# SSD groups normalised one by one, early branch products in an open PSUM bank, and four narrow units moved into the heads

**Profiler page.** One profiled execution on the slowest core, in us unless ns is written; L12 is line 12 of the kernel. 1 busy time (PEld: TensorE's weight loads), 2 busy tenths in 40 slices (PEclk: granted clock), 3 DMA queues, 4 the chain that ended last, 5 costly groups with the idle time before them and its releaser, 6 DMA issues.

```text
span 1094.4 us, 28263 instructions; the slowest of 8 cores (1087.0 to 1094.4 us)
## 1 busy us (share of the span) xinstructions
PE 930.7 (85%) x12337; PEld 612.7 (56%) x12337; DVE 463.4 (42%) x1196; ACT 276.9 (25%) x660; POOL 159.1 (15%) x234
## 2 busy tenths in 40 slices
PE   1889999999999999999999999986676647766665
PEld 0557777777777777777666767673345432222221
DVE  5255545554555555555433422230001445534432
ACT  5334334333333333333113202040000101100001
POOL 0021211112222221110100000000000033332310
PEclk9999999999999999999999999996556665555555
DMA  9978777887788778887676799999999989999996
GB/s 290 337 136 230 232 218 207 224 218 209 209 227 232 212 217 227 225 238 211 176 203 173 225 301 318 340 287 343 321 326 338 323 261 340 343 340 333 340 342 235
DMA packets 69658, 287.53 MB, mean 263 GB/s; under 512 B 7968, under 2 KB 8032, under 8 KB 61216
## 3 DMA queue, kind: packets, MB, share of 16 engines
q1 hardware_dynamic: 58896, 214.46, 63.7%
q0 software_dynamic: 10464, 71.05, 21.9%
q10 hardware_dynamic: 176, 0.23, 0.1%
HBM read 285.34 MB, written 0.36 MB: 261 GB/s over the span
## 4 chain that ended last, share of the span: by engine, by line
PE 64%; DMA 28%; DVE 4%; issue 3%; ACT 2%; SPq 0%; POOL 0%; POOLq 0%; ACTq 0%; DVEq 0%
PE ps_low L428 20%; PE ps_high L428 20%; DMA ring<-w_stream 12%; DMA ring<-up,arena 12%; PE ps_low L476 10%; PE ps_high L435 4%; DMA arena<-down,arena 2%; PE ps_low L435 1%; DMA arena<-const 1%; PE ps_high L799 1%; PE ps_low L806 1%; PE ps_low L576 1%; DVE arena L1340 1%; PE ps_low L502 1%; PE ps_low L583 1%
## 5 line engine op out<-in xcount | busy, mean ns | idle before, releaser
L476 PE MATMUL ps_low<-ring,arena 128*32 128x128 f32 (+1 forms) x4416 | 212.8, 320 | 46.4 <-DMA ring<-w_stream 42.5
L428 PE MATMUL ps_high<-arena,ring 128*64 128x272 f32 x1728 | 232.7, 397 | 5.3 <-DVE arena L1130 5.3
L428 PE MATMUL ps_low<-arena,ring 128*64 128x272 f32 x1664 | 213.4, 400 | 0.0
L476 PEld LDWEIGHTS ps_low<-ring,arena 128*32 128x32 f32 (+1 forms) x4416 | 142.7, 124 | 101.6 <-DMA ring<-w_stream 61.5
L428 PEld LDWEIGHTS ps_high<-arena,ring 128*64 128x64 f32 x1728 | 126.5, 138 | 49.8 <-DVE arena L1130 6.1
L428 PEld LDWEIGHTS ps_low<-arena,ring 128*64 128x64 f32 x1664 | 119.7, 139 | 55.3 <-issue 6.7
L1637 DVE SCALAR_TENSOR_TENSOR arena<-arena,ps_high 128x2048 f32<-128x2048 f32 x32 | 73.2, 2288 | 98.8 <-PE ps_high L799 98.8
L806 PE MATMUL ps_low<-ring,arena 128*32 128x512 f32 x256 | 61.9, 1058 | 52.3 <-DMA ring<-up,arena 49.7
L1715 POOL DMA_INDIRECT arena<-down,arena x32 | 30.2, 942 | 440.8 <-DVE arena L1598 354.0
L1178 DVE SCALAR_TENSOR_TENSOR arena<-arena 128x272 f32<-128x272 f32 (+1 forms) x216 | 90.3, 445 | 3.8
L799 PE MATMUL ps_high<-hf_hl,token_of 64*128 64x512 f32 x128 | 66.3, 667 | 8.6 <-DVE arena L1637 8.5
(11 more groups left out here) (265 smaller groups left out, 1011.1 us busy)
## 6 DMA issues: line engine op xcount, KB each, us to landing
ring<-w_stream SPq DMA_DIRECT2D x402, 512.0 KB, 7.8
arena<-gcs_scratch POOLq DMA_DIRECT2D x16, 192.0 KB, 8.4
arena<-xT SPq DMA_DIRECT2D x4, 544.0 KB, 7.6
arena<-const SPq DMA_DIRECT2D x1, 1024.0 KB, 14.6
arena<-gcs_scratch POOLq DMA_DIRECT2D x1, 512.0 KB, 17.4
arena<-down,arena POOLq DMA_INDIRECT x32, 32.3
ring<-up,arena POOLq DMA_INDIRECT x32, 34.0
arena<-xT POOLq DMA_DIRECT2D x1, 256.0 KB, 10.5
```

The lines of the kernel that those rows point to most:

```text
L428: last = mm(out[g, :], lhsT[:, g], rhs, start=start, stop=stop)
L476: last = mm(out[j * width:(j + 1) * width, 0:cols], tokens, ring[:, half % RING, at:at + cols], start=(part == 0), stop=(part == KT - 1))
```

**Starting point.**

- median of 3 runs: 1095.96 us (1095.76 to 1097.87)
- the profiled execution: 1096.26 us, span of its slowest core 1094.4 us
- spans of the 8 cores: 1087.0 to 1094.4 us
- PE busy, PEld busy: 930.7 us (85%), 612.7 us (56%)
- DVE, ACT, POOL busy: 463.4, 276.9, 159.1 us
- weight stream (queue 1): 214.46 MB, 63.7% of 16 engines' span
- gathers (queue 0): 71.05 MB, 21.9%
- HBM read over the span: 261 GB/s

**Computes.**

```python
def _group_rmsnorm(y, w):                       # 4 groups of 512 columns
    yg = _rms(y.reshape(shp[:-1] + (SSD_GROUPS, shp[-1] // SSD_GROUPS)))
    return yg.reshape(shp) * w

y = _ssd_chunked(xs, dt, A, bs, cs) + ssd_D[:, None] * xs
y_ssd = _group_rmsnorm(y * jax.nn.silu(z), ssd_norm_w)
...
o = _gated_delta_chunked(q, k, v, g, beta)      # 16 heads
y_gdn = _rmsnorm(o, gdn_norm_w) * jax.nn.silu(gate)
m = sigmoid(gate_ssd) * (y_ssd @ w_branch_ssd) + sigmoid(gate_gdn) * (y_gdn @ w_branch_gdn)
h = h + m @ w_out
h = h + peer(rmsnorm(h))                        # queries, top 16 of 16384 experts per head, 8 heads
return rmsnorm(h)
```

**Modification.**

1. The units z 1 to 3 and the last merge unit (`mix_ssd`, 3) leave the SSD stages and the last stage, and are narrow quarters of heads 3, 7, 11 and 14, as second unit of those heads (`G_PLAN_TWO`, `G_SECOND`). Each of these heads has 8 narrow quarters at each of its four places instead of 4.
2. Every SSD group is normalised in its own stage: multiply by z, square, sum of squares, root, reciprocal, two multiplies. The sum of squares lands in bank `m[0]`, and so does y, which was in `m[4]`.
3. Bank 6 (`m[4]`) is thereby free in the SSD stages. The first 12 quarters of each of the four `branch_ssd` units, which use groups 0 to 2, are taken early (`EARLY`): they accumulate side by side in that bank, which stays open through group 2 and half of group 3, and leave it in one copy of 512 columns. The last 4 quarters of each unit follow the fourth norm, and VectorE adds the early sum.
4. `S_PLANS` and the narrow units in it are arranged anew. The number of quarters stays 804.

```diff
+G_PLAN_TWO = ("", "", "1111", "111", "111", "111", "111", "NNNNNNNN", "11", "1", "1", "NNNNNNNN", "11", "11", "NNNNNNNN",
+              "11", "11", "NNNNNNNN", "11", "11", "")
+G_SECOND = {3: ("z", 1), 7: ("z", 2), 11: ("z", 3), 14: ("mix_ssd", 3)}
...
-    ("WWWWNNNNNNNN", "WWWWNNNNNNNN", "WWWWNNNNNNNN", "WWWWNNNNNNNN", "WWWW", "NNNNNNNN", "NNNNNNNN", ""),
...
+    ("WWWWNNNN", "WWWWNNNNNNNN", "WWWWNNNNNNNN", "WWWW", "WWWW", "NNNNNNNN", "NNNN", ""),
...
+_narrow = {1: unit("branch_gdn", 0), 2: unit("branch_gdn", 1) + unit("branch_gdn", 2),
+           3: EARLY_QUARTERS[0] + EARLY_QUARTERS[1], 4: unit("branch_gdn", 3) + EARLY_QUARTERS[2]}
...
+        _room = next((q for q in range(ENDS[_u], N_QUARTERS) if BANK[QUARTERS[q][0]] == BANK[_u]), N_QUARTERS) - ENDS[_u]
+        TURN_AT[ENDS[_u] - 1 + (0 if _last else min(TURN_LAG, _room))] = _u
...
+                if n == 0 and kind == "branch_ssd" and part % XB == 0:
+
+                    pe.wait_ge(K["y_part"], 4 * (part // XB + 1))
...
                 last.then_inc(K["s_y"], 1)
-                for n in range(4, 8):
+                fill(4)
+                pe.wait_ge(K["norm_sq"], g + 6)
+                for b in range(XB):
+                    last = mm(m[0][:, Y_SS], ones, y_sq[:, XB * g + b, :], start=(b == 0), stop=(b == XB - 1))
+                last.then_inc(K["y_ss"], 1)
+                for n in range(5, 8):
                     fill(n)
...
+                act.wait_ge(K["y_part"], 4 * g + 1)
+                A(y_sq[:, of_group, :], y_all[:, of_group, :], ACT.Square).then_inc(K["norm_sq"], 1)
+                fill(4)
+                act.wait_ge(K["y_ss"], g + 2)
+                A(y_rn[:, g, :], m[0][:, Y_SS], ACT.Sqrt, bias=C["eps"], scale=1.0 / (XB * P)).then_inc(K["y_std"], 1)
...
+                elif kind == "branch_ssd":
+                    dve.wait_ge(K["narrow_in"], COUNT[EARLY[-1]])
+                    V.tensor_tensor(out, turned_of(u).rearrange("p (a b) -> p a b", a=4), out, ALU.add) \
+                        .then_inc(K["narrow_in"], 1)
...
+                y_group = y_all[:, XB * g:XB * (g + 1), :]
+                dve.wait_ge(K["silus"], 2)
+                dve.wait_ge(K["s_yd"], XB * (g + 1))
+                V.tensor_tensor(y_group, y_group, z_all[:, XB * g:XB * (g + 1), :], ALU.mult).then_inc(K["y_part"], 1)
```

More of the change, by code:

```diff
@@ L113 @@
         _wide += unit("x", XB * _g + _b)
-    weave(S_PLANS[_g] if _g else G_PLAN_LAST, _wide, sum((unit(*u) for u in _narrow[_g]), []) if _g else unit("z", 0))
+    weave(S_PLANS[_g] if _g else G_PLAN_LAST, _wide, _narrow[_g] if _g else unit("z", 0))
 S_STARTS.append(len(QUARTERS))
-for _u in _narrow[SSD_GROUPS]:
-    weave(("N" * KT,), [], unit(*_u))
-for _kind in ("branch_ssd", "out", "query"):
+weave(("N" * 2 * KT,), [], _narrow[SSD_GROUPS])
+for _n in range(KT // 4):
+    weave(("N" * XB,), [], unit("branch_ssd", _n)[-XB:])
+for _kind in ("out", "query"):
     for _n in range(KT // 4):
@@ L460, in narrow @@
                 kind, n = UNITS[u]
-                if part == 0 and BEFORE[u] is not None:
+                start = (u, part) in (EARLY_QUARTERS[0][0], (u, 0 if kind != "branch_ssd" else KT - XB))
+                if start and BEFORE[u] is not None:
                     pe.wait_ge(K["wide_in" if IS_WIDE[BEFORE[u]] else "narrow_in"], COUNT[BEFORE[u]])
@@ L473, in narrow @@
                 cols = width * QW // P
+                early = u in EARLY
+                to = EARLY.index(u) * P if early else 0
                 for j in range(P // width):
                     at = (q % 2) * QW + j * cols
-                    last = mm(out[j * width:(j + 1) * width, 0:cols], tokens, ring[:, half % RING, at:at + cols],
-                              start=(part == 0), stop=(part == KT - 1))
+                    last = mm(out[j * width:(j + 1) * width, to:to + cols], tokens, ring[:, half % RING, at:at + cols],
+                              start=start, stop=(part == KT - 1 or (u, part) == EARLY_QUARTERS[-1][-1]),
+                              skip_group_check=early)
                 last.then_inc(K["quarter_done"], 1)
@@ L500, in turn @@
                 pe.wait_ge(K["narrow_out"], COUNT[u])
-                for i in range(WIDTH[UNITS[u][0]] // OWN):
-                    last = tr(out[:, i * P:(i + 1) * P], sums[:, i * P:(i + 1) * P], ident)
+                held = early_sums if u in EARLY else sums
+                for i in range(TURNS[u]):
+                    last = tr(out[:, i * P:(i + 1) * P], held[:, i * P:(i + 1) * P], ident)
                 last.then_inc(K["turned"], 1)
@@ L732, in _ @@
                 group_s(g)
-            stream(Y_SUMS_AT)
-            pe.wait_ge(K["norm_sq"], 6)
-            for b in range(XB):
-                last = mm(m[1][:, 0:SSD_GROUPS * OWN].rearrange("p (g t) -> p g t", t=OWN), ones,
-                          y_sq[:, :, :].rearrange("p (g b) t -> p g b t", b=XB)[:, :, b, :],
-                          start=(b == 0), stop=(b == XB - 1))
-            last.then_inc(K["y_ss"], 1)
             stream(Q_AT)
```

113 lines of the change are left out of this document (55 added, 58 removed).

**Forecast.** Up to the last wide quarter TensorE's matmuls were taken as the bound, behind it weight bytes. Saving 35.9 us of bytes minus 15.1 us of added TensorE time gave 20.8 us, from 1096.3 to 1075.5, median 1075 us, range 1069 to 1085.

**Effect.** Change in run time: -1.5%.

The changed kernel takes 1080.34 us in the median (1079.21 to 1081.07), against 1096.91 us for the kernel before on the same chip. The ratio is 0.985, with a 95% interval of 0.983 to 0.987: 16.6 us faster, where 20.8 us were forecast. Runs in which one die was disturbed are in the medians but not in the ranges, ratios and comparisons of this document. The profiled execution took 1079.62 us, 1.8 us around the span of its slowest core, core 4.

What follows compares the result with a forecast made beforehand.

Steps and rivals of the forecast that it cites:

- Bytes, 35.9 us: Behind the last wide quarter: 22 fewer halves to load, at 1.63 us each, save 35.9 us.
- some 131 us at about 323 GB/s: Sign: the stretch from last wide quarter to first gather takes some 131 us, 167 before, at about 323 GB/s.
- Heads, 15.6 us: Heads 3, 7, 11, 14: added quarters and transposes cost 14.0 us, turning the bank between two units 1.6 us.
- The bank's turn in the heads, 0.4 us each: Two-unit heads: first unit is turned and taken in before the second uses the bank, 0.4 us a head, 1.6 us.
- SSD stages, -0.5 us in sum (1.1 - 5.0 + 2.4 + 1.0): Before last wide quarter: back-to-back turn 1.1, fewer quarters and turn -5.0, three groups' sums of squares 2.4, group-0 wait 1.0 us.
- Nothing after the last wide quarter: Behind the last wide quarter, the last group's chain falls where TensorE waits for bytes and was costed at nothing.
- The sign that I gave: Narrow matmuls behind the last wide quarter wait for nothing but the stream; otherwise the prediction would be wrong.
- The cover of the norm: SSD groups: four wide quarters, 7.5 us, cover each norm's square with 4.9 us to spare; costed at nothing.
- the rival with lost cover: VectorE or ScalarE late in every SSD group: TensorE shows the chain three times, 11.7 us, 1087 us; chance 0.06.
- 280 GB/s in the second and third stage: Sign: the stream moves some 280 GB/s in the second and third SSD stage, where it moved 304 and 326.
- the stream was not slower: Rival: behind the last wide quarter 78 halves come at 304 GB/s, gain 14 us, 1082 us; chance 0.08.
- the ring was not empty: Slower-than-before rival: ring empty at the last wide quarter, 16 missing halves cost 26.1 us, 1101 us; chance 0.04.

Runs made afterwards that it cites:

- experiment 7: Changed kernel with at most three weight halves in flight up to the last wide quarter; ratio 0.982 to the kernel before.
- experiment 5: Changed kernel with at most two halves in flight (three from head 15 to the last wide quarter), every byte moved; ratio 1.033 to the kernel before.
- experiment 6: Changed kernel with 20 more narrow quarters ahead of the last wide one, at most two halves in flight (three from head 15); ratio 1.033.
- experiment 10: Changed kernel with 20 more narrow quarters ahead of the last wide one, at most three halves in flight up to that quarter; ratio 0.980.
- experiment 1: Kernel before with only the four units moved into heads and SSD plans refilled; norm and `branch_ssd` order unchanged; ratio 0.998.
- experiment 2: Changed kernel with the last merge unit put back behind the last wide quarter instead of in head 14; ratio 0.995 to the kernel before.
- experiment 8: Changed kernel with 20 more narrow quarters ahead of the last wide one, 168 instead of 188 behind it, stream unbounded; ratio 0.977.
- experiment 11: Changed kernel with 20 more narrow quarters ahead of the last wide one, at most three halves in flight in heads 0 to 14 only; ratio 0.973.

**Why the prediction was right, and where it was off.**

The time fell inside the range, 5 us above the forecast, and the mechanism is the forecast one. Step by step:

- **Bytes, 35.9 us.** Measured 34.8 us between the slowest cores, and 34.7 us in the mean of the eight (164.8 against 130.1 us), 32.7 us on core 4. The stretch of "some 131 us at about 323 GB/s" was 131.9 us with 326 GB/s behind the dip. The dip was deeper than in the earlier trace rows: 8.8 us at 193 GB/s. A ring that is full at the last wide quarter leaves the stream nearly idle for a moment (20 GB/s from 739 to 741 us), and I had carried over the dip of before.
- **Heads, 15.6 us.** This is the step that failed. Without the idle times it is 17.3 us (experiment 7, 435.43 against 418.16 us from head 0 to 14): 4.2 to 4.3 us for each of the first three heads and 4.6 for the fourth, instead of 3.9. In head 7 of experiment 7 (core 4) each of the four blocks takes 0.87 us more than one of four quarters, 3.5 us, and the turn with what stands around it 0.7 us. So of the 4.0 us for quarters and transpose, a quarter of a microsecond found room, where I had let half find it, on the strength of head 2. On top, the changed kernel takes 2.9 us more on core 4 than experiment 7 (20.2 - 17.3), at the places of its three "issue" entries for the most part (1.5 us by the entries themselves, 2.3 us by how much later the matmuls go on than in experiment 7). This term I had not foreseen at all and had put at nothing. The heads of before, with blocks of 4, show no such entry. But the earlier trace rows has 3.1 us of "issue", behind the last wide quarter, and I passed over it. Core 4 before has the same there, 1.3 us behind an instruction packet:

```profile
741.34 1.17 PE L476 MATMUL ps_low<-ring,arena 128*32 128x128 f32 x33 [2.15 <-issue]
```

- **The bank's turn in the heads, 0.4 us each.** Close. In head 14 the turn starts at 529.65 us and the next block at 530.49 us. The row of the matmuls shows no wait, but their weight loads wait 0.16 us for VectorE's copy of the turned unit (L1127). In experiment 7 the whole turn costs 0.7 us in head 7, where 0.25 + 0.4 were forecast.
- **SSD stages, -0.5 us in sum (1.1 - 5.0 + 2.4 + 1.0).** Measured from head 14 to the last wide quarter: 203.9 us before, 202.1 us after, -1.8 us. The back-to-back turn (0.39 + 0.39 us and a transpose) and the wait in group 0 (1.01 us) came out as forecast. The sums took 1.0 us each and not 0.8, but only two stand ahead of the last wide quarter; I had counted three, though the order showed the third behind it. Half of the remaining 0.9 us is a miscount: two turns more than I had counted are gone (of 0.26 us each; before, five stand from 620.70 to 694.82 us, after, two and the back-to-back one). The rest is not taken apart.
- **Nothing after the last wide quarter.** Held in the sum: the next narrow quarters follow at once, and behind them TensorE waits for the stream (30.9 us on core 4). The sign that I gave, narrow matmuls that wait for nothing but the stream, did not hold. They have 4.1 us of "issue" there on core 4 (4.2 before). 2.56 us of it end at 751.12 us, 1.4 us behind an instruction packet; the other 1.54 us stand on every core of both kernels, far from any such packet, and are not explained. The first costs nothing: from 749 to 751 us, with TensorE standing, the stream moved 315 GB/s.
- **The cover of the norm.** Held: the sums start without a wait at 634.06, 685.82 and 735.39 us. This speaks to the rival with lost cover, and to the rule of the Trainium skill named there ("ScalarE: Activation LUTs", section Table sets: the hidden batching unit): the root between the silus cost nothing that shows on TensorE.
- **280 GB/s in the second and third stage.** Held: 285 and 277 between the sums of squares, in 51.8 and 49.6 us.

Apart from the idle times the errors cancel, which is luck: 17.3 - 1.8 = 15.5 us against 15.1. What was missing is the idle time in the heads. Of the 4 us between forecast and result, the pacing of experiment 7 gives back some 3.

The rivals: the stream was not slower, the cover was not lost, and the ring was not empty. The last came true in experiments 5, 6 and 10, where fewer halves were in flight. There the stream's rate did depend on something that the earlier trace rows could not show, the number of halves queued.

**What to carry to other kernels.**

Where a first part waits for matmuls and a second for bytes, price each move twice: the halves taken from behind the last wide quarter, and the TensorE time put ahead of it; used on new kernels, the sum held within 3 us in experiments 1, 2 and 8. A deep queue of prefetches is not free: here it held up the fetch of TensorE's instructions. Look for idle time marked "issue" inside a block that has no wait, try a bound on the transfers in flight, and bound it only where the ring stays full, since one too few costs far more (ratio 1.033) than the bound can bring (0.3%).

**What the runs showed of the hardware.**

- **TensorE can run out of instructions.** With seven halves issued in 7 us, an instruction packet came late and TensorE stood for 1.84 us in the middle of a quarter. With a quarter of the bytes the "issue" entries in heads 0 to 14 were gone but for one of 0.16 us. With at most three halves in flight they were gone in experiment 7, and one was left in head 3, on one core, in each of experiments 10 and 11. How the queued halves hold the fetch back is not shown. The Trainium skill ("DMA: Bandwidth & Descriptors", section Queues, rings and completion order) says that a DMA engine takes turns between its queue rows packet by packet, a packet there being typically 9 to 17 descriptors. By that alone an instruction packet would wait for little more than the packet under way, however many halves are queued behind it, and the bound of three should change little. The runs differ with the number in flight, so either the turns are not the whole of it, or the delay arises elsewhere on the way.
- **Two halves of 512 KB in flight do not fill the stream.** One half per 2.4 us with two (experiment 5); with three 293 GB/s from 674 to 723 us on core 4 (experiment 10), where the unbounded stream of the same kernel moved 325 (experiment 8).
- **The delays are not the same twice.** The same kernel showed 738.1 and 730.8 us for the last wide quarter on core 0 in two executions. With three in flight the eight cores of experiment 7 agree within 1.9 us, where the changed kernel's lie 6.1 us apart.
